# Stick-breaking attention: the causal mask as a matrix product instead of masked copies

### Which function is being tuned?

```python
z = q @ k.T * scale                                  # per block of 128 queries
mask = k_pos[None, :] < q_pos[:, None]
log_1m = where(mask, log_sigmoid(-z), 0.0)
after = cumsum(log_1m, axis=3, reverse=True) - log_1m
attn = where(mask, exp(log_sigmoid(z) + after), 0.0)
o = attn @ v
```

### Which lines change?

On diagonal items the score product is left open, and a second product adds to the last 128 columns of the bank: the identity times a tile `hidden_keys` that is -1e30 where the key is hidden and 0 elsewhere. It is built once. Abs, Exp and Ln then give 0 there, the positive part is 0, and the subtraction gives about -1e30 by itself. The two masked copies for each head are gone, with the waits around them and the semaphore `diag_out`. The durations in `model1` are changed too, so that the order of all steps of this stage is computed anew.

```diff
+        hidden_keys = sb("hidden_keys", [P, P], st=s1)
...
-                    "s1": lambda: (..., [("PE", 0.1 + 1.07 * width)]),
+                    "s1": lambda: (..., [("PE", 0.1 + 1.07 * width + (0.45 if item_shape(*step[2:4])[2] else 0.0))]),
...
-                    "sw": lambda: (..., [[("DVE", 0.25 + 0.6 * width)], [("DVE", 0.15 + 1.15 * width)],
-                                         [("DVE", 0.25 + 0.6 * width), ("ACT", 0.15 + 0.45 * width)]][step[5]]),
+                    "sw": lambda: (..., [[("DVE", 0.1 + 0.6 * width)], [("DVE", 0.15 + 1.15 * width)],
+                                         [("DVE", 0.12 + 0.6 * width), ("ACT", 0.15 + 0.45 * width)]][step[5]]),
...
 # TensorE, step s1
-                        mm(t, zbank[h][:, 0:width], T["sq"][head, tile_cols(qb)], T["sk"][head, k0:k0 + width],
-                           True, True).then_inc(z_full[h], 1)
+                        i = mm(t, zbank[h][:, 0:width], T["sq"][head, tile_cols(qb)], T["sk"][head, k0:k0 + width],
+                               True, not on_diag)
+                        if not on_diag:
+                            i.then_inc(z_full[h], 1)
+                    for h in range(2 if on_diag else 0):
+                        t.wait_ge(mask_set, 1)
+                        mm(t, zbank[h][:, width - P:width], C["ident"], hidden_keys, False, True).then_inc(z_full[h], 1)
...
 # VectorE, once
+            v.mark(v.e.memset(hidden_keys, 0.0))
+            v.settle()
+            v.e.copy_predicated(hidden_keys, M["le"], far.broadcast_to([P, P])).then_inc(mask_set, 1)
...
 # VectorE, step sw
-                        if on_diag:
-                            v.wait_ge(v.own, written[h])
-                            written[h] = v.mark(v.e.copy_predicated(w[:, diag], M["le"], zero.broadcast_to([P, P])))
...
-                        if on_diag:
-                            v.wait_ge(arg_out[h], b + 1)
-                            v.e.copy_predicated(w[:, diag], M["le"], far.broadcast_to([P, P])).then_inc(diag_out[h], 1)
...
 # ScalarE, step sw
-                    if on_diag:
-                        a.wait_ge(diag_out[h], diag_nth(b) + 1)
-                    else:
-                        a.wait_ge(arg_out[h], b + 1)
+                    a.wait_ge(arg_out[h], b + 1)
```

More of the change, by code:

```diff
@@ L872, in model1 @@
                 return {
-                    "s1": lambda: ([("z", 0), ("z", 1), ("see", ("from", SB_K))], [("PE", 0.1 + 1.07 * width)]),
+                    "s1": lambda: ([("z", 0), ("z", 1), ("see", ("from", SB_K))], [("PE", 0.1 + 1.07 * width + (0.45 if item_shape(*step[2:4])[2] else 0.0))]),
                     "sl": lambda: ([("z", h), item], [("ACT", 0.45 + 1.35 * width)]),
-                    "sw": lambda: ([("z", h), item], [[("DVE", 0.25 + 0.6 * width)], [("DVE", 0.15 + 1.15 * width)],
-                                                      [("DVE", 0.25 + 0.6 * width), ("ACT", 0.15 + 0.45 * width)]][step[5]]),
+                    "sw": lambda: ([("z", h), item], [[("DVE", 0.1 + 0.6 * width)], [("DVE", 0.15 + 1.15 * width)],
+                                                      [("DVE", 0.12 + 0.6 * width), ("ACT", 0.15 + 0.45 * width)]][step[5]]),
                     "s2": lambda: ([item, ("turned", h)], [("PE", 0.1 + 0.45 * width), ("DVE" if h else "ACT", 0.15 + 0.45 * width)]),
@@ L982, in is_gate @@
             return IN_G <= ct < SB_Q or ct >= SB_G
-        z_full, ln_out, arg_out, diag_out, attn_out, av_full = ([sem(f"{n}{h}") for h in range(2)] for n in (
-            "z_full", "ln_out", "arg_out", "diag_out", "attn_out", "av_full"))
+        z_full, ln_out, arg_out, attn_out, av_full = ([sem(f"{n}{h}") for h in range(2)] for n in (
+            "z_full", "ln_out", "arg_out", "attn_out", "av_full"))
+        mask_set = sem("mask_set")
         o_out, o_sq, o_rs = (sem(n) for n in ("o_out", "o_sq", "o_rs"))
@@ L999, in build @@
         ITEMS = len(STICK)
-        def diag_nth(b):
-            return sum(item_shape(*item)[2] for (ht, *item), n in item_of.items() if n < b)
         def item_before(b):
@@ L1415, in mixers_vector @@
                     w = zbuf[h][b % 2]
-                    diag = slice(width - P, width)
                     if part == 0:
```

### What does the profiler show before the change?

One profiled execution on the slowest core, in us unless ns is written; L12 is line 12 of the kernel. 1 busy time (PEld: TensorE's weight loads), 2 busy tenths in 40 slices (PEclk: granted clock), 3 DMA queues, 4 the chain that ended last, 5 costly groups with the idle time before them and its releaser, 6 DMA issues.

```text
span 3018.3 us, 37922 instructions
## 1 busy us (share of the span) xinstructions
PE 2734.8 (91%) x15764; PEld 2135.5 (71%) x15764; DVE 1714.4 (57%) x2639; ACT 1172.5 (39%) x1837; POOL 80.1 (3%) x142
## 2 busy tenths in 40 slices
PE   5999998978888879888999999996989999999994
PEld 3787776855676754467888888874457888888883
DVE  3214236776788762645565565652355766767775
ACT  5213224564666650434465555641131222222122
POOL 0000001000000000000000000000000000000000
PEclk8999999989999998989999999997999999999998
DMA  5232222046010104200001110103011111111111
GB/s 227 83 111 99 84 73 103 29 140 209 22 36 15 64 10 160 82 21 29 29 29 36 43 36 29 36 29 139 1 49 42 42 56 49 56 49 42 42 35 56
DMA packets 52154, 190.33 MB, mean 63 GB/s; under 512 B 5776, under 2 KB 6160, under 8 KB 51984
## 3 DMA queue, kind: packets, MB, share of 16 engines
q1 hardware_dynamic: 44640, 161.18, 15.3%
q0 software_dynamic: 7344, 26.74, 2.2%
HBM read 156.96 MB, written 30.93 MB: 62 GB/s over the span
## 4 chain that ended last, share of the span: by engine, by line
PE 78%; DVE 12%; ACT 4%; issue 2%; DMA 1%; POOL 0%; POOLq 0%; SPq 0%; DVEq 0%; ACTq 0%
PE bank L430 76%; DVE z L1428 1%; PE bank L1060 1%; PE bank L1210 1%; DVE states_hi L2471 1%; DMA w<-w_ada 1%; PE bank L2193 1%; DVE z L1434 1%; DVE rows L2471 1%; DVE w_r L2370 0%; DVE z L1419 0%; ACT z L1612 0%; DVE tb L1371 0%; DVE h_high L1749 0%; ACT z L1610 0%
## 5 line engine op out<-in xcount | busy, mean ns | idle before, releaser
L430 PE MATMUL bank<-X_r,wp 128*128 128x512 f32 x1408 | 434.0, 389 | 0.0
L430 PEld LDWEIGHTS bank<-X_r,wp 128*128 128x128 f32 x1408 | 264.7, 188 | 55.3
L430 PE MATMUL bank<-hT_low,wp 128*128 128x512 f32 x704 | 274.8, 390 | 1.4 <-DVE hT_low L2813 1.4
L430 PE MATMUL bank<-h_low_r,wh 128*128 128x512 f32 x640 | 254.5, 398 | 8.7 <-DVE w_r L2370 5.8
L430 PE MATMUL bank<-wd,fa 128*128 128x512 f32 x1056 | 249.9, 397 | 10.1 <-issue 9.0
L430 PE MATMUL bank<-h_high_r,w_r 128*128 128x512 f32 x640 | 250.9, 392 | 0.0
L430 PE MATMUL bank<-h_high_r,wh 128*128 128x512 f32 x640 | 250.6, 392 | 0.0
L430 PEld LDWEIGHTS bank<-wd,fa 128*128 128x128 f32 x1056 | 198.9, 189 | 59.4 <-issue 9.4
L1747 DVE TENSOR_TENSOR prod<-bank,rows 128x512 f32<-128x512 f32 x208 | 142.3, 684 | 135.6 <-PE bank L430 135.6
L430 PE MATMUL bank<-h_low,w 128*128 128x512 f32 x528 | 210.7, 399 | 4.4 <-DVE w_r L1259 4.4
L430 PE MATMUL bank<-h_high,w_r 128*128 128x512 f32 x528 | 208.4, 395 | 0.0
(11 more groups left out here) (432 smaller groups left out, 5116.4 us busy)
## 6 DMA issues: line engine op xcount, KB each, us to landing
w<-w_ada SPq DMA_DIRECT2D x60, 512.0 KB, 5.3
w<-w_up SPq DMA_DIRECT2D x44, 512.0 KB, 3.8
w<-w_hg SPq DMA_DIRECT2D x40, 512.0 KB, 3.2
w<-w_in SPq DMA_DIRECT2D x33, 512.0 KB, 3.3
ahead_kept<-ahead POOLq DMA_DIRECT2D x29, 512.0 KB, 3.4
w<-w_down SPq DMA_DIRECT2D x22, 512.0 KB, 3.2
raw<-ahead_kept SPq DMA_DIRECT2D x9, 512.0 KB, 4.0
mixT<-mix_kept SPq DMA_DIRECT2D x8, 512.0 KB, 8.0
```

Of the source, the lines that this page charges most:

```text
L430: return t.e.matmul(o, lhsT, rhs, start=start, stop=stop, skip_group_check=True)
```

### How fast was the old version?

| | before |
|---|---|
| median time | 3020.3 us |
| profiled execution, time / span | 3020.46 / 3018.3 us |
| TensorE matmul busy | 2734.8 us, 91% of the span |
| VectorE busy | 1714.4 us, 57% |
| ScalarE busy | 1172.5 us, 39% |
| chain that ended last, by engine | PE 78%, DVE 12%, ACT 4%, issue 2%, DMA 1% |
| chain from 440 to 1180 us, by line | L430 (PE) 45.6%, issue 5.6%, L1428 (DVE) 4.3%, L1210 (PE) 3.7%, L1060 (PE) 3.6%, w_ada loads 3.5%, L1434 (DVE) 2.2%, L1419 (DVE) 1.8%, the rest smaller |

### What was predicted before the run?

Neither TensorE nor VectorE alone was taken to bound the stretch, but a chain of waits between them and ScalarE. Of 32 x 0.6 = 19 us, 12 were taken off: 3020 - 12 = 3008 us, range 2986 to 3028.

### Did it help?

The kernel needs nearly the same time, 0.24% more.

The changed kernel takes 3028.55 us (median of 13 runs) against 3022.96 us before (13 runs). The ratio is 1.0024, with a 95% interval from 1.0013 to 1.0035: about 7 us slower, where 12 us faster were forecast. The forecast's range ended at 3028. The ratio goes by the fast executions alone: one of the 13 before took 4252.1 us.

What follows compares the result with a forecast made beforehand.

Steps and rivals of the forecast that it cites:

- the 12 us of gain: Attention stage: 0.6 us net per diagonal item, 19 us over 32, for half to two thirds of the stretch: 12 us off.
- The sizes: Attention stage: 128 masked copies, 39 us, leave VectorE; 64 products, 17 us for the 32 diagonal items, go to TensorE.
- The latency: Diagonal items: products ahead of the first Abs delay it by 0.5 to 0.8 us in all.
- The failed step: Stretch from 470 to 1127 us: TensorE, busy 574 of 657 us, does not bound alone; products cost at most 0.8 us per item.
- the added products cost instead: Where RWKV saturates TensorE, near 480 to 600 us, the added products cost time instead of the change gaining.
- The worth of the copies: Diagonal items: two heads save 4 x 0.34 = 1.4 us of VectorE in series; 44 us with gaps over all 128 copies.
- The order computed anew: Order of the stage's steps: computing it anew can move the result by about 10 us either way.
- the rest of the span: Everything outside the stretch from about 470 to 1127 us: left as it is.

### Why was the prediction wrong: in this stage most of TensorE's time is paid, and little of VectorE's?

The main cause: the change adds 17 us to TensorE, which paces most of the attention stage, and takes 36 us from VectorE, which mostly does not. The products added alone, with the masked copies kept, made the kernel 18 us slower (ratio 1.0060); the masked copies left out alone made it only 6 us faster (0.9977). The two together, in the order of steps before, took 1.0006 of before, so the 12 us of gain are missing without the new order. The 5 us between that and the measured 1.0024 go with a lower granted clock, as told below.

- **The sizes were right.** The forecast took 39 us of masked copies off VectorE and put 17 us of products on TensorE. Measured in the traces: 36 us less on VectorE over the span, and 17.3 us more on TensorE in the stage (574.0 to 591.3), of which some 3 us are the clock (77 us of the stage at the lower level instead of 71). With the products alone it was 14.0 us. The latency was about right too: the forecast had the first Abs 0.5 to 0.8 us later, and it came 0.4 us later (from 0.87 to 1.29 us after the item's scores, medians of the 32 diagonal items, with the order kept).

- **The failed step: that TensorE's idle time would take the products.** The forecast saw TensorE busy for 574 of 657 us, concluded that it "alone" did not bound the stage, and charged a product only as latency ahead of an item's first Abs, 0.8 us at most, to be netted against VectorE's 1.4 us. It even said that in the third to half of the stage that TensorE sets "the added products cost instead", and then put that cost at nothing in its sum; by its own prices it is 6 to 8 of the 17 us. Measured, the 17 us of products cost about 18: the same 64 products moved behind the products with the values, where no softmax waits for them, made the kernel 17 us slower (ratio 1.0064), just as at the scores. So it is not mainly the latency ahead of the softmax that costs. And with the mask of each head directly behind its scores, which started the first Abs no more than 0.05 us sooner but made TensorE's score products busy 26.7 us longer, the stage took 19.7 us more than with both masks last, and the kernel some 27 (ratios 1.0097 and 1.0006). The idle 66 to 82 us of eight kernels are room only in small part: they lie in short pieces while TensorE, whose steps run in a fixed order, waits for the next one's operands. With the products added and the copies kept, the idle time shrank by only 3.3 us at the scores and 4.6 us at the values. In the changed kernel it shrank by 14.4 us: 6.6 with both halves of the change in the order before, the rest with the new order.

- **The worth of the copies was mis-sized.** The forecast credited 32 items with 1.4 us each, 44 us of VectorE's time with its gaps, before netting. With the copies left out and no products added, VectorE was busy 35 us less, and the stage shrank by 7.9 us, the time by 6. A diagonal item is shortened, but TensorE's next step is mostly not one that waits for it. Of its 80.7 us of idle time before the change, only 20.7 ended with a step of the softmax that the copies delay:

```profile
PE bank L430 <- DVE z L1434: 10.8, 7, 5.4
PE bank L1210 <- ACT z L1625: 9.9, 9, 2.3
```

  These are the next scores waiting for the subtraction, and the turning of the weights waiting for the last Exp (us in total, times, longest).

- **The order computed anew did not spoil the gain, but it came with a lower clock.** With the change made but the old order kept, the kernel took 1.0006 (0.9995 to 1.0017) of before: still no gain. In the traces the attention stage of the change is even 3.3 us shorter in the new order than in the old (657.6 and 660.9 us). The new order given to the kernel before, for which it was not computed, cost 16 us; the same 4680 products were busy 11.4 us longer there, at a mean granted clock of 0.93 instead of 0.95. Over whole executions both pairs that differ in the order alone show it: the kernel before was granted 0.954 to 0.959 (20 executions) in its order and 0.949 to 0.953 (5) in the new one, and the changed kernel 0.956 to 0.960 (12) in the old order and 0.950 to 0.956 (13) in the new one. The forecast allowed 10 us for the order, but for waits, not for the clock.

- **The forecast left "the rest of the span" as it was.** The stage starts 1.5 us later, and the second block, with an unchanged program, took 1885.6 instead of 1882.8 us; these are 4 of the 7 us by which the span grew. One small part has a visible source: the table `hidden_keys` is built on VectorE ahead of the first split of weights, at 59.4 us, and TensorE's wait there grew from 3.38 to 3.83 us. The same change in the old order starts its stage 0.4 us earlier than before, so the 1.5 us are not the table's.

At first sight the parts do not add up. With the products in place, taking the copies away brought 17 us (3039.86 to 3022.47), but 6 without them; in the traces of the stage alone it is 4.5 and 7.9 us. The rest lies in the second block, whose program is the same in all kernels and which took 1877 to 1892 us. There TensorE's busy time moves with it (1738.05 us where it took 1880.0, 1750.79 where it took 1892.4), and the clock records of the two traces have TensorE at the lower level for 152 us of the first and 179 us of the second: half of the difference is 14 us, against 12.7 us of busy time.

The granted clock of each execution accounts for most of the gap. Its mean was 0.9565 with the kernel before, 0.9548 with the products and the copies, 0.9562 without either, 0.9580 with the whole change in the old order and 0.9537 in the new one. Among executions of one and the same kernel, 0.001 less of it goes with some 1.8 us more of span. This is an estimate, the common slope over the executions of all kernels measured here; single kernels give 1.0 to 3.1. By it the products cost 14 us and the copies give back 8 at the clock of the kernel before, 6 together, and the whole change in the old order costs 4. The 0.0043 of clock between the old order and the new is worth 8 us by the same slope, more than the 5 us by which the new one is slower. What stays open is why one kernel is granted less than another: no run moved the clock by itself. So what the two halves of the change cost and give back explains why the gain of 12 us did not come; the exact loss of 7 us also holds a part that goes with the clock.

### What carries over to other kernels?

An engine that is busy 88% of a stage and runs its steps in a fixed order can be the pacemaker, although another one holds a large part of the chain: ask what a microsecond more on each engine would cost, and do not book its idle time as room. Moving work from VectorE to TensorE pays only where VectorE sets the pace; here 36 us taken bought about 6 to 8, and 17 us given cost 11 to 18. And take the granted clock of every execution beside its time: here 0.001 of it went with 1.8 us, so that kernels a few us apart can't be compared without it. And where two products on half of the array's rows stand next to each other, put nothing between them.

### What did the runs show of the hardware that was not expected?

Two heads' score products, each on 64 of the 128 rows, overlap when issued back to back: 1.13 us for four instructions of 512 columns, against 1.09 us for two alone. The Trainium skill says in "TensorEngine Tiling (Array Packing)", Key Properties, that tiles of the array operate independently and in parallel, and that a change of tiling mode drains the engine. The first agrees with 1.13 us against twice 1.09. For the second the timeline has a hint only: the mask products take 0.42 us from their start to the next start between two score products (1119.37 to 1119.79), but 0.54 us for two of them in a row (1094.04 to 1094.58), 0.27 each. That the engine drains, no run shows by itself.

The granted clock of TensorE differed between two orders of the same work: the same 4680 products in another order ran at a mean of 0.93 instead of 0.95 of full speed, and were busy 11.4 us longer. Over the whole execution the clock was 0.949 to 0.953 in five executions of one order, and 0.954 to 0.959 in twenty of the other.
